# GpSimd makes every fourth low half of the weights in the last output projection

**Profiler page.** The page is one execution under the profiler, slowest core; times in us unless marked ns, Lnnn a source line. Parts: engine busy times, 40 slices in busy tenths (PEclk is TensorE's granted clock), DMA queues, the critical chain, the costliest instruction groups (busy, mean ns, idle before and its releaser), DMA issues.

```text
span 643.3 us, 10144 instructions; the slowest of 8 cores (642.1 to 643.3 us)
## 1 busy us (share of the span) xinstructions
PE 622.5 (97%) x4370; PEld 552.4 (86%) x4370; DVE 341.0 (53%) x447; ACT 295.6 (46%) x354; POOL 1.2 (0%) x9
## 2 busy tenths in 40 slices
PE   6999999999999999999999999999999999999787
PEld 5656999999999999998999965679999999999553
DVE  3788433356454252222322289973565564753997
ACT  4665325545439152222212267862534343344584
POOL 0000000000000000000000000000000000000000
PEclk8899999999999999999999999999999999999899
DMA  8999999459419833788549899999999999999990
GB/s 245 331 338 334 326 314 323 189 171 303 181 53 318 286 133 134 257 263 261 198 151 320 282 304 344 340 344 338 338 330 347 342 338 345 326 340 336 343 324 17
DMA packets 30735, 178.65 MB, mean 278 GB/s; under 512 B 3228, under 2 KB 7452, under 8 KB 10268
## 3 DMA queue, kind: packets, MB, share of 16 engines
q1 hardware_dynamic: 30320, 177.29, 82.7%
q10 hardware_dynamic: 372, 0.73, 0.5%
HBM read 177.48 MB, written 0.52 MB: 277 GB/s over the span
## 4 chain that ended last, share of the span: by engine, by line
PE 86%; DVE 9%; ACT 2%; DMA 1%; issue 1%; ACTq 0%; SPq 0%; DVEq 0%
PE ps L978 18%; PE ps L1189 18%; PE ps L1084 10%; PE ps L1146 9%; PE ps L1003 9%; PE ps L1065 8%; PE ps L1165 8%; DVE w_low L304 6%; PE ps L1112 2%; DMA ring<-w_wide 1%; PE ps L1100 1%; PE ps L1010 1%; PE ps L1015 0%; ACT w_high L403 0%; PE ps L1017 0%
## 5 line engine op out<-in xcount | busy, mean ns | idle before, releaser
L304 DVE TENSOR_TENSOR w_low<-ring,w_high 128x1024 fp32r<-128x1024 f32 x102 | 121.3, 1221 | 84.5 <-ACT w_high L403 84.3
L403 ACT CAST w_high<-ring 128x1024 fp32r<-128x1024 f32 x102 | 104.0, 1046 | 93.1 <-PE ps L978 50.0
L304 DVE TENSOR_TENSOR w_low<-late_ring,w_high 128x1024 fp32r<-128x1024 f32 x60 | 71.3, 1218 | 45.9 <-ACT w_high L403 45.8
L403 ACT CAST w_high<-late_ring 128x1024 fp32r<-128x1024 f32 x60 | 61.2, 1047 | 50.2 <-PE ps L1003 32.9
L1084 PE MATMUL ps<-qp,x_halves 128*128 128x288 f32 (+2 forms) x528 | 78.3, 297 | 0.0
L1165 PEld LDWEIGHTS ps<-u,ring 128*128 128x128 f32 x512 | 68.6, 191 | 3.0
L1084 PEld LDWEIGHTS ps<-qp,x_halves 128*128 128x128 f32 x528 | 69.1, 190 | 0.1
L1165 PE MATMUL ps<-u,ring 128*128 128x72 f32 x512 | 66.9, 266 | 0.0
L674 DVE SCALAR_TENSOR_TENSOR qp<-ps,prm,qp 128x360 fp32r<-128x360 f32 (+1 forms) x48 | 29.6, 618 | 63.8 <-ACT qp L430 63.7
L1146 PE MATMUL ps<-a,x_split 128*128 128x180 f32 (+5 forms) x432 | 63.3, 303 | 0.0
L1065 PE MATMUL ps<-q_scaled,ring 128*128 128x72 f32 x512 | 62.8, 271 | 0.1
(11 more groups left out here) (139 smaller groups left out, 708.8 us busy)
## 6 DMA issues: line engine op xcount, KB each, us to landing
ring<-w_wide SPq DMA_DIRECT2D x51, 1024.0 KB, 20.2
late_ring<-w_wide SPq DMA_DIRECT2D x29, 1024.0 KB, 22.6
ring<-w_k SPq DMA_DIRECT2D x16, 1024.0 KB, 14.1
ring<-w_v SPq DMA_DIRECT2D x16, 1024.0 KB, 11.1
late_ring<-w_n SPq DMA_DIRECT2D x16, 1024.0 KB, 21.7
ring<-w_n SPq DMA_DIRECT2D x13, 1024.0 KB, 20.5
ring<-w_g SPq DMA_DIRECT2D x8, 1024.0 KB, 7.8
last_a<-w_wide SPq DMA_DIRECT2D x5, 1024.0 KB, 23.8
```

Of the source, the lines that this page charges most:

```text
L304: return engine.tensor_tensor(wl[:, n % SPLITS, :], raw_part(w, i), wh[:, n % SPLITS, :].bitcast(F32), ALU.subtract)
L403: nc.scalar.copy(wh[:, n % SPLITS, :], raw_part(w, i)).then_inc(w_hi, 1)
```

**Starting point.**

| | before |
|---|---|
| time, median of 3 runs | 645.0 us (644.78 to 645.45) |
| the profiled execution | 645.1 us, span 643.3 us on its slowest core |
| PE, DVE, ACT, POOL busy | 622.5, 341.0, 295.6, 1.2 us |
| granted TensorE clock, mean of a core | 0.988 to 0.995 |
| low halves (`w_low`), one | 1218 to 1221 ns |
| high halves (`w_high`), one | 1046 to 1047 ns |

**Reference program.**

```python
def short_conv_mixer(xn, w_in, conv_w, conv_b, w_out):
    b_gate, c_gate, u, gate = jnp.split(xn @ w_in, 4, axis=-1)
    cu = c_gate * u
    y = lax.conv_general_dilated(cu, conv_w[:, None, :], ...) + conv_b
    return (b_gate * y * jax.nn.silu(gate)) @ w_out

def reference(x, ...):
    for i in range(DEPTH):
        xn = rmsnorm(x, norm_g[i])
        ...
        x = x + y.astype(x.dtype)
    return x
```

**Patch.**

`on_gpsimd(n)` holds for half pieces 146, 150, 154, 158, 162, 166 and 170. Their subtraction is issued on GpSimd instead of VectorE, with the same operands, and raises a semaphore of its own, `w_lo_pool`. `lows(n, pooled)` counts how many low halves of one kind there are up to n; TensorE and the DMA queue wait with it on the semaphore of the engine that makes the half piece in question. VectorE's `w_low` returns at once for those. ScalarE's casts, the four buffers and `w_used` are as they were.

```diff
--- before.py
+++ after.py
@@ -156,6 +156,16 @@
 LOADS, SLOT_OF = [what for what, _ in ORDER], [i for _, i in ORDER]
 LOAD_OF = {what: n for n, what in enumerate(LOADS)}
 BEFORE = [[m for m in range(n) if SLOT_OF[m] == SLOT_OF[n]] for n in range(len(LOADS))]
+
+
+def on_gpsimd(n):
+
+    return n >= HALVES * W_OUT1 and n % 4 == 2 and n < HALVES * W_END - 2
+
+
+def lows(n, pooled):
+
+    return sum(on_gpsimd(m) == pooled for m in range(n + 1))
 
 
 def wait(engine, semaphore, value):
@@ -260,6 +270,7 @@
         rs_steps, rs_root = sem("rs_steps"), sem("rs_root")
         xk_hi, xk_lo, xd_hi, xd_lo = sem("xk_hi"), sem("xk_lo"), sem("xd_hi"), sem("xd_lo")
         w_hi, w_lo, w_used = sem("w_hi"), sem("w_lo"), sem("w_used")
+        w_lo_pool = sem("w_lo_pool")
         q_read, q_t, q_ready = sem("q_read"), sem("q_t"), sem("q_ready")
         qp_ready, qp_hi, qp_lo = sem("qp_ready"), sem("qp_hi"), sem("qp_lo")
         scored, z_read, softplus, sp_done = sem("scored"), sem("z_read"), sem("softplus"), sem("sp_done")
@@ -303,6 +314,9 @@
         def low_part(engine, n, w, i):
             return engine.tensor_tensor(wl[:, n % SPLITS, :], raw_part(w, i), wh[:, n % SPLITS, :].bitcast(F32), ALU.subtract)
 
+        def wait_low(engine, n):
+            engine.wait_ge(w_lo_pool if on_gpsimd(n) else w_lo, lows(n, on_gpsimd(n)))
+
         def raw_part(w, i):
             return slot(("wide", w, i // 2))[:, PART * (i % 2):PART * (i % 2 + 1)]
 
@@ -332,7 +346,8 @@
 
                 kind, g, i = what
                 if kind == "wide":
-                    sp.wait_ge(w_lo, HALVES * g + 2 * i + 2)
+                    wait_low(sp, HALVES * g + 2 * i)
+                    wait_low(sp, HALVES * g + 2 * i + 1)
                 elif kind == "k":
                     sp.wait_ge(qp_ready, len(CHUNKS) * (g + 1))
                 elif kind == "g":
@@ -389,6 +404,10 @@
                                pattern=[[-1, P]], channel_multiplier=1).then_inc(consts, 1)
             pool.affine_select(out=ident[:, :], in_=ident[:, :], compare_op=ALU.not_equal, fill=1.0, base=0,
                                pattern=[[-1, P]], channel_multiplier=1).then_inc(consts, 1)
+            for n in range(HALVES * W_OUT1, HALVES * W_END):
+                if on_gpsimd(n):
+                    pool.wait_ge(w_hi, n + 1)
+                    low_part(nc.gpsimd, n, *divmod(n, HALVES)).then_inc(w_lo_pool, 1)
 
         @block.scalar
         def _(act):
@@ -613,6 +632,8 @@
         @block.vector
         def _(dve):
             def w_low(n):
+                if on_gpsimd(n):
+                    return
                 dve.wait_ge(w_hi, n + 1)
                 low_part(nc.vector, n, *divmod(n, HALVES)).then_inc(w_lo, 1)
 
@@ -969,7 +990,7 @@
 
                 n = HALVES * w + i
                 if m0 == 0:
-                    pe.wait_ge(w_lo, n + 1)
+                    wait_low(pe, n)
                 for m in range(m0, m1):
                     k, product = divmod(m, 3)
                     kt = PART_KT * i + k
```

**After the run.** New time over old: 1.0122, so slower.

The changed kernel takes 653.1 us (median of three runs) where the kernel before takes 645.2 us (median of four): a ratio of 1.0122, 95% interval 1.0104 to 1.0140. A fourth run of the changed kernel, 744.0 us with four of its cores at a granted clock of 0.81 to 0.83, is left out. The changed kernel is 7.9 us slower; 650.5 us was forecast, with 641.3 to 653.5 as the range.

What follows compares the result with a forecast made beforehand. VectorE's low halves were taken to bound the last projection. Lined-up passes add 7.0 us, overlap with the addition takes off 1.5: +5.5 on 645.0 gives 650.5 us, range 641.3 to 653.5.

Steps and rivals of the forecast that it cites:

- VectorE bounds the last projection: Last projection: VectorE's low halves end every wait from 604.59 us on, 1.14 us each, against TensorE's 0.93 per half piece.
- GpSimd's pass at 2.3 us: Low half on GpSimd: eight times its 128-column pass of 0.29 us; a second input could only lengthen it.
- the passes line up: Last projection: if both engines cannot read two SBUF tensors together, passes total 40.7 us instead of 33.7, plus 7.0.
- the sum: Last projection, passes lined up: 20 x 1.14 + 6 x 2.3 + 3 x 1.36 = 40.7 us, against 33.7 before.
- the +5.5 that was given: Whole kernel, likeliest case: 7.0 us more from lined-up passes, less 1.5 for overlap with the addition.
- 1.5 us of it are saved by overlap with the addition out of PSUM: Last projection: VectorE's addition to the output may run beside a GpSimd pass, taking 1.5 us off the 7.0.
- The other side: Last projection, engines side by side: slot 2's loop takes 4.6 us against 5.2, ending 3.5 us sooner; faster had 0.30.
- TensorE's, 0.93 us: Slot 2's loop in the last projection: TensorE's products for one half piece, counted at 0.93 us of the 4.6.
- a pass of 2.9 us: Last projection, engines side by side: GpSimd pass length at which the 3.5 us gain would be gone.

**Why the kernel is slower, and what the prediction had right and wrong.**

**The cause.** In the last projection a GpSimd subtraction and a VectorE subtraction, each with both inputs in SBUF, do not run side by side; one waits until the other is through. VectorE was the limit there, and each pass taken off it, 1.14 us, came back as 2.36 us of GpSimd's in which VectorE stands still: 6 x (2.36 - 1.14) = 7.3 us of the 7.9 us measured (653.1 us beside 645.2). With GpSimd's seven passes replaced by fills that write the same buffer for 2.55 us and read nothing, the kernel took 645.1 us, 1.0004 of the kernel before (0.9994 to 1.0013), against 1.0122 with the subtractions. So the loss goes away when GpSimd's pass no longer reads SBUF, and not when it is short. Between no input and two, the account is less sharp: with a multiplication that reads one tensor in place of the subtraction, the kernel took 650.7 us beside 644.9 (1.0095). It did not hold VectorE when it had started first, but it waited behind VectorE's passes, and at 2.77 us it is also the longer pass.

**That VectorE bounds the last projection: right.** Without the seven passes on any engine the kernel took 642.7 us beside 646.1, ratio 0.9949. The same run shows the ceiling, 3.4 us, beyond which ScalarE's casts and, late, the arrival of the weights set the pace.

**GpSimd's pass at 2.3 us, estimated as eight times the 0.29 us of its 128-column pass: right, with some luck.** The one that met no VectorE pass took 2.36 us. But the scaling was from another operation, with one input, and it does not hold in general: eight times the 128-column fill gives 1.6 us where a fill of 1024 columns took 0.95, and the multiplication with one input took 2.77, longer than the subtraction with two.

**That the passes line up, +7.0 us in the sum: right, and closer to the 7.9 us measured than the +5.5 that was given.** When VectorE was made to wait for each GpSimd pass, eight half pieces took 13.0 us, and the sum of six VectorE passes of 1.14, two of GpSimd's of 2.36 and two additions of 0.68 is 12.9. In the changed kernel the stage went from 37.1 to 44.2 us on the median core, 7.1 more. The Trainium skill, in SBUF — State Buffer, "Who interferes with whom", says that a VectorE instruction with two SBUF inputs contends with a GpSimd one that reads SBUF, and not with one that only writes it. By that rule the subtractions line up and the fills don't; the traces agree, with three VectorE passes in 4.80 us beside a GpSimd subtraction and in 3.50 beside the fills. For the multiplication with one input they agree only in part: it waited, but beside it the three VectorE passes took 3.50 us too.

**That 1.5 us of it are saved by overlap with the addition out of PSUM: wrong. This term was mis-sized, its true size is nil.** The addition can only be covered if GpSimd has a pass to run at that moment. It had none: on the slowest core the additions end at 614.30 and 628.08 us and GpSimd's next pass begins at 614.44 and 628.17, when ScalarE's cast is done; at the third no GpSimd pass was under way, and on the other seven cores no GpSimd pass meets an addition either. Without that term the forecast is 645.0 + 7.0 = 652.0 us.

**What was not in the sum.** Twice on each core GpSimd's pass came while VectorE's passes followed each other closely; it then took 5.1 to 5.6 us, as it waited until three VectorE passes were through. On the slowest core TensorE stood idle for 2.15 us behind each of these waits. On each of the eight cores at least one of the two waits was followed by a spell at the lower clock (a mean of 0.76 to 0.78 between 619 and 626 us, or between 633 and 640), with products 0.43 us apart instead of 0.23. On the two cores where the stage took longest, 45.6 us, both were, and on a third, which took 44.5. The first of the two rounds of eight half pieces took 12.9 us on the one core where the clock held in it, and 13.05 to 13.8 on the others. The time is that of the slowest core, so this may be the last microsecond of the 7.9. It was not shown to be: with extra products that kept the clock up, all cores needed 43.8 to 44.0 us for the stage, but the time stayed at 1.0126 of the kernel before (1.0111 to 1.0141). Making VectorE's next pass wait for GpSimd's did not help either (1.0127); it moves waiting from GpSimd to VectorE.

**The other side, 641.5 us if both run side by side: its mechanism did not occur, and its price was too good.** In it the loop of the third buffer sets the pace (ScalarE casts, GpSimd subtracts, TensorE multiplies, once per four half pieces), and it took 4.6 us for a round, against 5.2 before. Its gain of 3.5 us is more than the 3.4 us that leaving the passes out altogether gave. With the fills, where nothing contends, a round took 5.0 us (ScalarE 1.05, the fills 2.55, TensorE 1.21 for four products that start from idle, 0.2 of signals), and the kernel came out even. With 2.36 us for the pass that would be 4.8 us, about 0.4 less than before in each of five or six rounds, an estimate of some 2 us and not 3.5; and as 5.0 us a round gave no gain at all, even that may be too much. The term too small was TensorE's, 0.93 us where 1.21 was measured. That the gain would be gone only with a pass of 2.9 us was wrong too: it was gone at 2.55.

**What to carry to other kernels.**

Before moving an elementwise pass from VectorE to GpSimd, look at where the inputs of both lie. If both engines read SBUF at that time with two inputs each, add GpSimd's pass to VectorE's time when you take VectorE's own pass off it; by the passes measured here, 2.36 us against 1.14, such a move loses. It costs nothing where VectorE would otherwise be idle, as for the first of the seven here. Where VectorE is busy with something that doesn't meet GpSimd's reads it may pay, which no run here shows. And do not count a partial overlap unless the trace shows that the second engine has something to run at that moment.

**What the runs showed of the hardware that was not expected.**

- A GpSimd subtraction that comes while VectorE's passes follow each other closely waited in these traces for the first gap, not for the pass under way: 5.48 us instead of 2.36, behind three passes, where the gap was 0.16 us; on the eight cores 5.09 to 5.55 us. The Trainium skill, SBUF — State Buffer, "Who interferes with whom", has the one that starts first hold the shared pair of ports for its whole instruction; for VectorE's stream the traces show a hold over several.
- GpSimd with one input, a multiplication by a constant over 128 x 1024, took 2.77 us, more than the subtraction of two tensors with 2.36. The Trainium skill, GPSIMD Engine Reference, "Engine selection", puts one-input operations at roughly line rate; this one is not, and the measurement decides.
- That one-input pass did not hold VectorE when it had started first (three passes in 3.50 us on every core), but waited behind VectorE's stream all the same (4.91 us). The kernel with it took 1.0095 of the time before.
- A GpSimd fill of 1024 columns took 0.95 us, with VectorE and without.
